# Identity products ahead of the matmuls of the inversion levels, in the recurrent part of a hybrid decoder step

## The chip, the cores and the metric

One core of one Trainium2 chip runs the whole program. The metric is the device time of one execution in microseconds. TensorE's clock has two levels here, 1.2 and 2.4 GHz; the profile gives what was granted as a share of the full one, so 0.50 is 1.2 GHz and 1.00 is 2.4 GHz.

## What is computed

The reference is one inference step of one decoder layer, for a prompt of 1024 tokens and 8 samples of 4 tokens. One input projection feeds two groups of heads: a sparse-attention group, and a recurrent (RWKV-7) group of 8 heads of 64 channels. Both outputs go through an output projection, a layer norm, a gated feed-forward part with a short convolution, and a second layer norm. What the change touches lies in the recurrent group, whose core is this scan over tokens:

```python
def step(S, inp):
    r_t, w_t, k_t, v_t, kk_t, a_t = inp
    sa = jnp.einsum('bhij,bhj->bhi', S, -kk_t)
    S = (S * w_t[:, :, None, :] + sa[..., None] * (kk_t * a_t)[:, :, None, :]
         + v_t[..., None] * k_t[:, :, None, :])
    return S, jnp.einsum('bhij,bhj->bhi', S, r_t)
```

The identity products that the change adds enter no result: each is overwritten by the next product into the same bank.

## The kernel before, in words

The kernel is written engine by engine. TensorE (PE), VectorE (DVE), ScalarE (ACT), GpSimd (POOL) and the sync engine (SP) each have an instruction stream of their own, and semaphores order them. The eight PSUM banks are used in rotation: plan_banks writes out the whole sequence of bank jobs, job n lies in bank n % 8, and open_bank makes PE wait until job n - 8 has been read by ACT or DVE. wait_job lets a reader wait for PE, and emptied waits until a bank has been read.

The scan over tokens is done in chunks of 64 tokens. The prompt's recurrent work is cut into eight items (item i is a pair of heads, i // 2, and a half of the prompt, i % 2). In each item a unit lower triangular 64x64 matrix is inverted for every head and chunk. That is done in place in XI, by doubling: level 0 is taken from the scores themselves, and levels 1 to 5 follow, each in two steps.

- level_products (step "lp", line 1084 before): for level l, 16 small products of the masked scores AL with the changed rows of XI into two banks ("p"), and four transposes of XI into a third ("t", line 1103, L1103). ACT copies them out, to PP (L1450) and TI (L1452).
- level_update (step "lx"): 16 small products of TI and PP into two banks ("x"). DVE subtracts them from XI (L1673).

So lp waits for DVE's L1673 of the level before, and lx waits for ACT's L1450 and L1452: every level is one round through three engines. The sequence of all steps of the recurrent part is written out by hand in RW_PERIOD, which rw_order turns into one list for all engines. In a period, items in different phases share PE: levels 1 and 2 of an item stand at the end of one period ("lp", "a", 1 and so on), levels 3, 4 and 5 at the start and in the middle of the next ("lp", "b", 3). Between them stand steps of other items, such as "ch" (one product that carries the state on, read by DVE's L1699), "zg" and "bo" (128x512 products), "tl" (transposes, L1042), "sm" and "am" (scores), "wz", "gh", "ry". DVE has a long row of operations of its own after level 3's update: "fin" and "fo" (L1637 to L1719). Item 0 runs beside the work for the samples, whose steps begin with z ("zgate", "zsquare", "zbo", "ztl", "zload"). In the last periods nothing new comes in, so item 7 has few steps of other items beside it.

Every matmul of a helper mm is line 2641 (L2641) in the profile, and has two records there when its operands are f32; a transpose has one.

Of the kernel before, what the change touches and what calls it, by code (L numbers as in the profile page):

```python
# [25 lines left out]
P = 128  # L26
# [197 lines left out]
def sample_banks(b, kind, g):  # L224
# [8 lines left out]
    if kind == "sheads":  # L233
# [20 lines left out]
RW_SAMPLE = {(2, "lp", 3): ("zexp", "zbo"), (2, "lx", 3): ("zfin",), (2, "bo"): ("ztl",), (2, "bon"): ("zsm",), (2, "fin", 2): ("zload",), (2, "tl", 1): ("za2",),  # L254
             (2, "tl", 3): ("zx",), (2, "sm", 1): ("zwt",), (2, "am"): ("zws",), (2, "xi"): ("zy",), (2, "bv"): ("zst",), (2, "lp", 1): ("zcen",),
             (3, "bo"): ("zout",), (2, "gh"): ("zvar",), (2, "exp", 0): ("zrstd",), (3, "lx", 3): ("zfo",), (3, "tl", 1): ("zmxl",)}


def rw_order():
# [216 lines left out]
def step_kernel(nc, i, o):  # L476

    ctx = ExitStack()
    with ctx:
# [64 lines left out]
        def con(name, *shape):  # L544
            at, n = CONST_AT[name]
            a = CON[:, at:at + n]
            if len(shape) == 2:
                return a.rearrange("p (a b) -> p a b", b=shape[1])
            return a

        IDN, CMASK, REP, SELS = con("ident"), con("cmask"), con("rep"), con("sels")
# [109 lines left out]
        def open_bank(pe, name):  # L661

            n = plan.number(name)
            if n >= 8:
                pe.wait_ge(freed[plan.by[n - 8]], plan.nth[n - 8])
            return banks[n % 8]
# [6 lines left out]
        def emptied(eng, name):  # L673

            n = plan.number(name)
            eng.wait_ge(freed[plan.by[n]], plan.nth[n])
# [251 lines left out]
        def changed(a, l):  # L928

            return a.rearrange("p (n x m) -> p n x m", x=2, m=1 << l)[:, :, 1, :]  # L930
# [77 lines left out]
        def rw_tensor(pe, mm, out_halves):  # L1008
# [60 lines left out]
            def bv(i):  # L1069
# [8 lines left out]
                        last = mm(b[s, D * n:D * n + D], sm[s, n, 2, :], tlq[s, k, 0, D * h:D * h + D], True, True)  # L1078
                last.then_inc(filled, 1)

            def level_products(i, l):
                x, al = XI[i % 2], AL[i % 2][l % 2]
                if l == 1:
                    pe.wait_ge(xi_ready, i + 1)
                else:
                    emptied(pe, ("x", i, l - 1, 1))
                if l < 5:
                    pe.wait_ge(al_ready[i % 2], 4 * (i // 2) + l)
                else:
                    emptied(pe, ("am", i, 1))  # L1090
                    al = AM[i % 2]
                bs = [open_bank(pe, ("p", i, l, m)) for m in range(2)]
                for w in range(4):
                    for e in range(2):
                        for m in range(2):
                            rows, cols = (BOTH[m], BOTH[e]) if l < 5 else (slice(D * m + 32, D * m + D), slice(D * e, D * e + 32))
                            last = mm(bs[m][cols, 32 * w:32 * w + 32], al[rows, 2 * w + e, 0:(C if l < 5 else 32)],
                                      changed(x[rows, 2 * w + e, :], l), True, True)
                            if (w, e) == (3, 1):
                                last.then_inc(filled, 1)  # L1100
                b = open_bank(pe, ("t", i, l))
                for w in range(4):
                    last = nc.tensor.transpose(b[:, P * w:P * w + P], flat(x[:, 2 * w:2 * w + 2, :]), IDN)  # L1103
                last.then_inc(filled, 1)

            def level_update(i, l):
                ti, pp = TI[i % 2], PP[i % 2]
                emptied(pe, ("p", i, l, 1))
                emptied(pe, ("t", i, l))
                bs = [open_bank(pe, ("x", i, l, e)) for e in range(2)]  # L1110
                for w in range(4):
                    for m in range(2):
                        for e in range(2):
                            rows = BOTH[e] if l < 5 else slice(D * e, D * e + 32)
                            last = mm(bs[e][BOTH[m], 32 * w:32 * w + 32], ti[rows, w, m, :], pp[rows, m, w, :], True, True)
                            if (w, m) == (3, 1):
                                last.then_inc(filled, 1)
# [241 lines left out]
            def zvar(_):  # L1359
                emptied(pe, ("zcen", 0))  # L1360
                channel_sums("zvar", 0, ONES2, flat(ZSQ), P)

            steps = {"gate": gate, "ss": ss, "bo": bo, "tl": tl, "sm": score_products, "am": am, "bv": bv, "lp": level_products,
                     "lx": level_update, "wz": wz, "gh": gh, "ry": ry, "ch": ch, "y": y, "cen": cen, "var": var, "zg": zg, "out": out,
                     "zgate": zgate, "zsquare": zsquare, "zbo": zbo, "ztl": ztl, "zsm": zsm, "za2": za2, "zx": zx, "zwt": zwt,
                     "zws": zws, "zy": zy, "zst": zst, "zcen": zcen, "zvar": zvar, "zload": zload, "zout": zout}
# [1957 lines left out]
```

## Time and profile before

| what | us |
|---|---|
| three runs | 1596.76, 1604.92, 1611.58 |
| their median | 1604.92 |
| the profiled execution, its own time | 1603.67 |
| its span, first to last instruction | 1601.9 |
| around the span | 1.77 |
| mean granted TensorE clock | 0.971 of full |

How to read it: the durations below come from the profiled execution, so sums are made against 1603.67 us. The recurrent part takes from about 530 to about 834 us of the span.

### The profile page before, as it was taken

Reading aid. Unit: us, or ns where it says so; the run is one execution under the profiler, and the core shown is the slowest. Engines: PE = TensorE matmul, PEld = TensorE weight load, DVE = VectorE, ACT = ScalarE, POOL = GpSimd, SP = SyncE. Lnnn points to the kernel's source line nnn. Section 1 sums busy time; section 2 is a strip of 40 time slices with the busy share of each in tenths; the row PEclk is TensorE's granted clock in tenths of the full one; section 3 lists DMA queues with packets and bytes.
Section 4 is the critical chain, followed back from the end, with each engine's and each line's share of the span. In section 5 each row is a group of like instructions: output and inputs, shape, how many; then the busy total and the mean of one; then the engine's idle time right before and its main releaser. Section 6 shows DMA issues by size and latency. Waiting matters only on the chain.

```text
span 1601.9 us, 40922 instructions
## 1 busy us (share of the span) xinstructions
PE 1523.0 (95%) x17379; PEld 1187.9 (74%) x17379; DVE 1124.9 (70%) x2445; ACT 722.4 (45%) x1286; POOL 256.0 (16%) x180
## 2 busy tenths in 40 slices
PE   6999999998999888999979999999999999999998
PEld 4586666664577666776758967888888888888887
DVE  3699999997877757777532989988888885000056
ACT  4743333114589646776462135555555554311200
POOL 2433211002221111111123000000000002322100
PEclk9999999997999899998789999999999999999999
DMA  8223122235340302110232210111222223711001
GB/s 298 71 80 134 33 74 81 80 105 191 131 137 21 74 23 62 37 56 18 69 124 80 111 52 27 65 69 54 80 87 88 81 81 130 308 63 54 27 31 79
DMA packets 53934, 138.75 MB, mean 87 GB/s; under 512 B 17658, under 2 KB 24570, under 8 KB 46426
## 3 DMA queue, kind: packets, MB, share of 16 engines
q1 hardware_dynamic: 52666, 135.10, 24.4%
q8 instruction: 138, 2.26, 0.6%
q0 software_dynamic: 1088, 1.05, 0.2%
q14 instruction: 42, 0.34, 0.1%
HBM read 106.41 MB, written 29.72 MB: 85 GB/s over the span
## 4 chain that ended last, share of the span: by engine, by line
PE 83%; DVE 10%; ACT 4%; issue 3%; DMA 1%; SPq 0%; DVEq 0%; ACTq 0%
PE bank L2641 78%; PE bank L2808 1%; PE bank L1103 1%; DVE arena L2302 1%; PE bank L1042 1%; DVE arena L3024 1%; DVE arena L3152 1%; DVE arena L2336 1%; DMA arena<-oht 1%; PE bank L2005 0%; ACT arena L1452 0%; PE bank L2824 0%; ACT arena L2956 0%; ACT arena L2949 0%; DVE arena L1673 0%
## 5 line engine op out<-in xcount | busy, mean ns | idle before, releaser
L2641 PE MATMUL bank<-arena 128*128 128x256 f16 (+14 forms) x16640 | 1432.3, 278 | 66.0 <-issue 12.7
L2641 PEld LDWEIGHTS bank<-arena 128*128 128x128 f16 (+8 forms) x16640 | 1106.7, 119 | 388.1 <-issue 110.7
L3064 DVE TENSOR_SCALAR_CACHE_REDUCE arena<-arena 128x384 bf16<-128x384 f32 (+6 forms) x231 | 196.9, 917 | 1.2
L3195 POOL TENSOR_TENSOR arena<-arena 128x2048 f16<-128x2048 f32 x32 | 130.3, 4073 | 405.9 <-ACT arena L2851 394.2
L2850 ACT ACTIVATE arena<-arena 128x2048 f16<-128x2048 f32 x32 | 61.0, 1906 | 160.6 <-PE bank L2641 132.9
L2867 ACT ACTIVATE arena<-bank 128x352 f32<-128x352 f32 x72 | 33.1, 462 | 183.6 <-PE bank L2641 183.6
L2496 POOL COPY arena<-arena 128x2 f32<-128x2 f32 x22 | 22.4, 1019 | 426.6 <-DVE arena L2436 326.7
L2467 DVE COPY arena<-bank 128x256 f32<-128x256 f32 x4 | 1.7, 424 | 121.5 <-PE bank L2641 121.5
L2159 ACT ACTIVATE arena<-arena 128x1024 f16<-128x1024 f32 x76 | 65.9, 937 | 35.8 <-DVEq L2327 35.8
L2214 ACT ACTIVATE arena<-bank 128x264 f32<-128x264 f32 x114 | 43.4, 389 | 79.3 <-PE bank L2641 79.3
L2336 DVE SCALAR_TENSOR_TENSOR arena<-arena 128x1024 f16<-128x1024 f32 x76 | 77.7, 1086 | 0.0
L1849 POOL TENSOR_TENSOR arena<-arena 128x512 f32<-128x512 f32 x32 | 40.9, 1288 | 223.8 <-ACT arena L1441 121.8
L3224 POOL TENSOR_TENSOR arena<-arena 128x512 f32<-128x512 f32 (+1 forms) x32 | 38.5, 1205 | 181.4 <-DVE arena L3152 110.1
L2851 ACT ACTIVATE arena<-arena 128x2048 f32<-128x2048 f32 x32 | 60.7, 1898 | 0.0
L3152 DVE CUSTOM_DVE_ANT_0 arena<-bank,arena 128x256 f32<-128x256 f32 (+1 forms) x144 | 52.0, 418 | 8.2 <-PE bank L2641 7.8
L2476 DVE SCALAR_TENSOR_TENSOR arena<-bank,arena 128x512 f32<-128x512 f32 (+2 forms) x24 | 13.0, 553 | 60.0 <-PE bank L2641 60.0
L2956 ACT ACTIVATE arena<-arena 128x128 f32<-128x128 f32 (+7 forms) x64 | 48.9, 770 | 0.8 <-DVE arena L3157 0.8
L2428 DVE SCALAR_TENSOR_TENSOR arena<-bank,arena 128x264 f32<-128x264 f32 x38 | 16.2, 432 | 39.3 <-PE bank L2641 20.1
L2808 PE MATMUL bank<-arena 128*128 128x128 f32 x288 | 38.3, 277 | 2.4 <-ACT arena L2956 1.2
L2263 DVE SCALAR_TENSOR_TENSOR arena<-bank,arena 128x256 f32<-128x256 f32 (+1 forms) x36 | 14.4, 419 | 34.4 <-PE bank L2641 34.3
L2148 ACT ACTIVATE arena<-arena 128x2048 f32<-128x2048 f32 x19 | 36.2, 1903 | 0.0
L2808 PEld LDWEIGHTS bank<-arena 128*128 128x128 f32 x288 | 33.0, 143 | 3.4 <-ACT arena L2956 1.6
(291 smaller groups left out, 1418.9 us busy)
## 6 DMA issues: line engine op xcount, KB each, us to landing
arena<-slabs SPq DMA_DIRECT2D x53, 1024.0 KB, 5.0
arena<-kcache SPq DMA_DIRECT2D x32, 256.0 KB, 4.2
arena<-vcache SPq DMA_DIRECT2D x32, 256.0 KB, 5.1
prw<-arena SPq DMA_DIRECT2D x42, 176.0 KB, 1.9
hd<-arena SPq DMA_DIRECT2D x11, 528.0 KB, 2.7
arena<-xt SPq DMA_DIRECT2D x8, 528.0 KB, 11.4
x1d<-arena SPq DMA_DIRECT2D x8, 512.0 KB, 2.6
arena<-x1d SPq DMA_DIRECT2D x1, 4096.0 KB, 19.3
```

Of the source, the lines that this page charges most:

```text
L1849: pool.tensor_tensor(AL[i % 2][l % 2], AM[i % 2], bc(ML[:, l - 1, :], 8), ALU.mult).then_inc(al_ready[i % 2], 1)
L2159: ins = act.activation(UWH[f % 2][:, 512 * c0:512 * c1], up_source(f, g), ACT.Copy)
L2214: act.activation(dst[:, TC * n:TC * n + TC], bank((name + "up", f, n))[:, 0:TC], ACT.Copy, scale=UN).then_inc(part_read, 1)
L2336: dve.scalar_tensor_tensor(UWL[f % 2][:, s], up_source(f, g), 1.0, UWH[f % 2][:, s], ALU.mult, ALU.subtract).then_inc(uw_lo if g < 3 else ...
L2641: return nc.tensor.matmul(out, lhsT, rhs, start=start, stop=stop, skip_group_check=True)
L2808: last = nc.tensor.transpose(b[:, P * n:P * n + P], PB[:, u % 2, h2, P * k:P * k + P], IDN)
L2850: act.activation(WH[r].rearrange("p a b -> p (a b)"), STG[s], ACT.Copy, scale=WSC).then_inc(slab_hi, 1)
L2851: act.activation(STG[s], STG[s], ACT.Copy, scale=WSC).then_inc(slab_scaled, 1)
L2956: act.activation(PB[:, u % 2, h2, 0:P * (j + 1)], PB[:, u % 2, h2, 0:P * (j + 1)], ACT.Exp, scale=-1.0, bias=NMX[:, n:n + 1], accum_out=SU ...
L3064: last = dve.tensor_scalar(junk, a, s, None, op, ALU.add, accum_out=cnt[:, k:k + 1])
L3152: ins = dve.tensor_tensor_reduce(PB[:, u % 2, h2, k0:k0 + kn], b[:, c:c + kn], m, -(D ** -0.5), 3.0e38, ALU.add, ALU.min, MXC[:, r, n:n + 1])
L3195: pool.tensor_tensor(WL[r].rearrange("p a b -> p (a b)"), STG[s], WH[r].rearrange("p a b -> p (a b)"), ALU.subtract).then_inc(slab_lo, 1)
```

## The change

Two helpers and a table are added. busy_products issues n products of the 128x128 f32 identity IDN with itself into the first 128 columns of a bank. level_products and level_update first open their banks (before, they did so after their other waits), then issue such products into the first of the two, and only then wait for the data of the level. The tables say how many: for item 0, BUSY_FIRST gives 3, 4, 4 and 3 in levels 1 to 4, in lp and in lx alike, 28 in all. For items 1 to 7, BUSY_SCORES gives 3 ahead of lp of level 3 and 2 ahead of lp of level 4, and BUSY_UPDATES 4 ahead of lx of level 3, 9 an item and 63 in all. Together there are 91 products. The streams of DVE, ACT, POOL and SP hold the same operations in the same order.

```diff
+BUSY_SCORES, BUSY_UPDATES, BUSY_FIRST = {3: 3, 4: 2}, {3: 4}, {1: 3, 2: 4, 3: 4, 4: 3}
...
+            def busy_products(b, n):
+
+                for _ in range(n):
+                    mm(b[:, 0:P], IDN, IDN, True, True)
+
             def level_products(i, l):
+                bs = [open_bank(pe, ("p", i, l, m)) for m in range(2)]
+                busy_products(bs[0], BUSY_FIRST.get(l, 0) if i == 0 else BUSY_SCORES.get(l, 0))
                 x, al = XI[i % 2], AL[i % 2][l % 2]
                 if l == 1:
                     pe.wait_ge(xi_ready, i + 1)
...
-                bs = [open_bank(pe, ("p", i, l, m)) for m in range(2)]
...
             def level_update(i, l):
                 ti, pp = TI[i % 2], PP[i % 2]
+                bs = [open_bank(pe, ("x", i, l, e)) for e in range(2)]
+                busy_products(bs[0], BUSY_FIRST.get(l, 0) if i == 0 else BUSY_UPDATES.get(l, 0))
                 emptied(pe, ("p", i, l, 1))
                 emptied(pe, ("t", i, l))
-                bs = [open_bank(pe, ("x", i, l, e)) for e in range(2)]
```

How PE's order changes is seen at two places. The first is levels 3 and 4 of an item other than item 0, before. 64x32 x16 is an lp or lx, 128x128 x4 at L1103 the transposes of lp, 64x64 x2 a "ch", 128x512 x2 "zg" and "bo". Each mm counts once here.

```order
L2641 MATMUL bank<-arena 64x32 x32
L1103 MATMUL bank<-arena 128x128 x4
L2641 MATMUL bank<-arena 64x64 x2
L2641 MATMUL bank<-arena 64x32 x16
L2641 MATMUL bank<-arena 64x64 x2
L2641 MATMUL bank<-arena 64x32 x16
L1103 MATMUL bank<-arena 128x128 x4
L2641 MATMUL bank<-arena 128x512 x2
```

The same place now (the lines have moved: L2641 is L2651, L1103 is L1112):

```order
L2651 MATMUL bank<-arena 64x32 x16
L2651 MATMUL bank<-arena 128x128 x3
L2651 MATMUL bank<-arena 64x32 x16
L1112 MATMUL bank<-arena 128x128 x4
L2651 MATMUL bank<-arena 64x64 x2
L2651 MATMUL bank<-arena 128x128 x4
L2651 MATMUL bank<-arena 64x32 x16
L2651 MATMUL bank<-arena 64x64 x2
L2651 MATMUL bank<-arena 128x128 x2
L2651 MATMUL bank<-arena 64x32 x16
L1112 MATMUL bank<-arena 128x128 x4
L2651 MATMUL bank<-arena 128x512 x2
```

The 128x128 rows at L2651 are new, between lx of level 2 and lp of level 3, ahead of lx of level 3, and ahead of lp of level 4; nothing else has moved.

The second place is item 0, levels 2 and 3, before. Each 128x128 at L2641 is a step of the samples ("zsquare", then "zbo").

```order
L1103 MATMUL bank<-arena 128x128 x4
L2641 MATMUL bank<-arena 128x128
L2641 MATMUL bank<-arena 64x32 x32
L1103 MATMUL bank<-arena 128x128 x4
L2641 MATMUL bank<-arena 128x128
L2641 MATMUL bank<-arena 64x32 x32
L1103 MATMUL bank<-arena 128x128 x4
```

And now:

```order
L1112 MATMUL bank<-arena 128x128 x4
L2651 MATMUL bank<-arena 128x128 x5
L2651 MATMUL bank<-arena 64x32 x16
L2651 MATMUL bank<-arena 128x128 x4
L2651 MATMUL bank<-arena 64x32 x16
L1112 MATMUL bank<-arena 128x128 x4
L2651 MATMUL bank<-arena 128x128 x5
L2651 MATMUL bank<-arena 64x32 x16
L2651 MATMUL bank<-arena 128x128 x3
L2651 MATMUL bank<-arena 64x32 x16
L1112 MATMUL bank<-arena 128x128 x4
```

A row of x5 is the samples' product and four identity products behind it, which stand between that product and lx.

## Rows read from the trace of the kernel before

**Rows 1.** The page: granted clock in 40 slices, and the chain by engine

```profile
PEclk9999999997999899998789999999999999999999
...
PE 83%; DVE 10%; ACT 4%; issue 3%; DMA 1%; SPq 0%; DVEq 0%; ACTq 0%
```

**Rows 2.** Low-clock stretches: window, us, busy us (count) of PE, PEld, DVE, ACT, POOL, clock

```profile
536.90:540.30 3.40, 3.40 (x61) 3.10 (x58) 0.70 (x3) 2.14 (x7) 1.26 (x2) 0.51 0.42 93
547.10:557.40 10.30, 8.62 (x144) 6.26 (x143) 8.94 (x22) 5.12 (x16) 0.00 (x0) 0.51 0.01 3
...
728.00:734.70 6.70, 6.33 (x49) 3.42 (x47) 6.52 (x13) 1.30 (x4) 0.00 (x0) 0.50 0.01 2
...
789.40:803.00 13.60, 12.53 (x205) 9.78 (x199) 5.42 (x15) 4.69 (x10) 0.00 (x0) 0.50 0.39 142
sum 54.20, PE 49.76 PEld 34.44 DVE 33.93 ACT 17.68 POOL 1.26; mean PE 6.22 PEld 4.30 DVE 4.24 ACT 2.21 POOL 0.16
```

**Rows 3.** The same view by period, from lx of level 3 to the next item's

```profile
633.08:664.35 31.27, 27.28 (x754) 21.22 (x755) 23.59 (x53) 21.43 (x49) 5.04 (x4) 1.00 0.15 46
...
695.75:727.33 31.58, 28.87 (x755) 22.40 (x755) 23.46 (x52) 21.44 (x49) 5.04 (x4) 0.95 0.14 46
727.33:758.74 31.41, 29.67 (x754) 22.38 (x755) 23.36 (x50) 21.43 (x49) 5.05 (x4) 0.89 0.02 4
...
788.95:803.58 14.63, 13.56 (x230) 10.81 (x232) 5.42 (x15) 5.14 (x11) 0.00 (x0) 0.53 0.40 146
```

**Rows 4.** Timeline of PE, item 2: start, us, operation [idle before <-releaser]

```profile
631.09 0.67 PE L2641 MATMUL bank<-arena 64*64 64x32 f32 x32 [0.58 <-DVE arena L1673]
...
633.08 0.81 PE L2641 MATMUL bank<-arena 64*64 64x32 f32 x36 [0.47 <-ACT arena L1452]
634.33 0.67 PE L2641 MATMUL bank<-arena 64*64 64x32 f32 x32 [0.44 <-DVE arena L1673]
...
641.74 1.09 PE L1042 MATMUL bank<-arena 128*128 128x128 f32 x8
```

**Rows 5.** Timeline of PE, item 5, the same steps

```profile
727.33 0.88 PE L2641 MATMUL bank<-arena 64*64 64x32 f32 x36 [0.79 <-ACT arena L1452]
728.58 1.08 PE L2641 MATMUL bank<-arena 64*64 64x32 f32 x32 [0.37 <-DVE arena L1673]
729.59 1.11 PE L1103 MATMUL bank<-arena 128*128 128x128 f32 x4
...
736.35 1.09 PE L1042 MATMUL bank<-arena 128*128 128x128 f32 x8
```

**Rows 6.** Chain that ended last, item 0: start us, us, what

```profile
535.40 3.49 PE bank L2641 x70
...
539.94 1.07 PE bank L2641 x2
...
551.17 1.08 PE bank L2641 x32
552.25 1.04 PE bank L1103 x4
553.29 3.57 PE bank L2641 x66
```

**Rows 7.** Chain in item 2, and groups by form (count | busy us, mean ns)

```profile
631.76 0.60 PE bank L1103 x4
...
641.81 1.02 PE bank L1042 x8
...
L2641 PE MATMUL bank<-arena 128*128 128x128 f32 x8 | 2.2, 357 | 1.0 <-DVE arena L1755 1.0
```

**Rows 8.** Chain, item 7

```profile
791.54 1.04 PE bank L1103 x4
792.58 3.00 PE bank L2641 x35
...
800.23 3.32 PE bank L2641 x32
```

## The prediction

> **What bounds the kernel now.** I read the page first. The chain is 83% PE, and the row of the granted clock shows that PE has its full clock but for a few slices [rows 1]. So I looked for the low clock itself, in short windows over the recurrent part. It stands at 0.50, that is 1.2 GHz, in eight stretches of 54.20 us in sum [rows 2]: one early in item 0, one of 10.30 us in the middle of item 0, one in the samples' work, then one each in items 3 to 6 behind lx of level 3, and one of 13.60 us in item 7. At 2.4 GHz at most half of 54.20 us, 27 us, could go, if every low microsecond were PE streaming on the chain. The third view, by period, shows that most are not: item 2, at full clock, takes 31.27 us from lx of level 3 to the next, and periods with a low stretch take 31.58 and 31.41 us [rows 3]. Six low microseconds cost tenths of one there, since DVE is busy 6.52 of the 6.70 us [rows 2] with its own row of operations and PE waits for it at the end. Where the chain is PE itself it is otherwise: in item 0 from 551.17 on [rows 6], and in item 7, where PE is busy 13.56 of 14.63 us [rows 3, 8].
>
> What PE did before a fall is short work with gaps: in item 5 it was idle 0.79 us before lx of level 3, ran 0.88 us of 64x64 tiles, was idle 0.37 us, and ran at half speed from then (1.08 us where item 2 has 0.67) [rows 4, 5]. Item 2 had the same steps with gaps of 0.47 and 0.44 us and no fall. So the engine is near the point at which the clock is withdrawn, and a few full-array products could keep it.
>
> **Price of an identity product.** The trace has no such product, but it has four 128x128 products on a full array in the samples' steps, and they make eight records [rows 7]; so one is two records. Eight records of 128 columns back to back take 1.02 us with the last one's way out (about 0.17 us), so each streams 0.107 us [rows 7]. One product is 0.21 us, three are 0.64, four 0.85, two 0.43; at 1.2 GHz double. The 91 are 19.4 us at full clock, which bounds the cost from above if none were hidden; from below it is nothing.
>
> **Items 1 to 7, what is hidden.** A gap in the timeline is counted from the end of the last record, whose way out of the array the next may overlap, so there is 0.17 us more room than it says. Ahead of lp of level 3: 0.64 in 0.58 + 0.17 us [rows 4], hidden beside DVE's L1673. Ahead of lp of level 4: 0.43 in 0.44 + 0.17, hidden. Ahead of lx of level 3: 0.85 in 0.79 + 0.17, hidden behind ACT's L1452 in items 3 to 6 [rows 5], but in 0.47 + 0.17 it is 0.2 us late in item 2 [rows 4], and in items 1 and 7, which look the same. DVE's row waits for it, so this is on the chain: **+0.6 us**. The banks opened earlier were read long before (the job eight back is a level or a "ch" earlier), so the moved waits cost nothing; were one late, the products behind it would be late by their own length at most.
>
> **Items 3 to 6, what the clock gives.** From lx of level 3 to the second tl takes 8.66 us at full clock and 9.02 in item 5 [rows 4, 5]; by whole periods the difference is 0.14 and 0.31 us [rows 3]. I take 0.25 us for each of four: **-1.0 us**. What is late next is DVE's row, which no clock of PE shortens. Bounds: nothing, and 0.36 each, -1.4.
>
> **Item 0, the cost.** Here the products stand in other places. Three ahead of lp of level 1 stand in a stretch where the chain is PE [rows 6], already at low clock: between 0.64 and 1.28 us, and 0.64 because the stretch ends at 540.3 and what is pushed beyond it runs at full clock. Three ahead of lx of level 1, behind the 512-column product at 539.94: PE is late by 0.64 and DVE, busy until shortly after, by 0.5. Four ahead of lx of level 2, behind the samples' product that waited for DVE (the idle 1.0 us of its row in rows 7 lies before that product, and not before the four): DVE then waits 0.7 us more. Level 3's lp: 0.1. Level 4's lx lies in dense PE work: 0.64. The other eleven products, ahead of lp of levels 2 and 4 and lx of level 3, fall into waits and cost nothing. Sum **+2.6 us**; bounds: nothing, and 28 x 0.21 = 6.0.
>
> **Item 0, what the clock gives.** If it stays up from 547 on, only what is on the chain counts: lp of level 4 1.08 to 0.67, its transposes 1.04 to 0.60, and of the 3.57 us behind them, which are 512-column and small products, an estimated 1.6 [rows 4, 6, 7]. **-2.5 us**. The first stretch stays: its fall lies before the first added product. The stretch in the samples' work lies where nothing is added, and stays too.
>
> **Item 7.** If the clock stays up from 789.4: lp of level 4 gives 0.41 and its transposes 0.44 us [rows 4, 7, 8], the 3.00 us behind them an estimated 1.4 [rows 8]. Nothing is added at level 5, where PE has little but small tiles, and I expect the fall some 6 us later instead, so that the 3.32 us of wz stay as they are [rows 8]. **-2.3 us**. Held to the end, with about 1.6 of the 3.32 us and 1.3 in between, it would be -5.2.
>
> **Sum.** +0.6 - 1.0 + 2.6 - 2.5 - 2.3 = -2.6 us: 1603.67 becomes 1601.1 in an execution like the profiled one. That one lies 1.25 us below the median of the runs, 1604.92, so I predict a median of **1602.3 us**. The runs of before spread over 14.8 us; about 1%, 16 us, is what a measurement of this kernel can tell from no change.
>
> **A rule that speaks against it.** The row first: the fall in item 5 comes though no gap around it is longer than 0.79 us, and item 2 with gaps of 0.58 us has none [rows 4, 5]. The Trainium skill ("TensorE: Matmul & The Clock Gate", section "Why this matters for your kernels") says that clock drops come from idle gaps between bursts of matmuls, and puts these at lengths that no gap here reaches. By that rule alone the clock would not have fallen here, and products that fill such gaps would be pure cost, as in the second rival. The trace differs from it, since the clock does fall; whether added products keep it no run shown here tells.
>
> **Rivals.**
> First, the clock holds further: item 7 stays up to the end, -5.2 in place of -2.3, and the rest as above. 1599.4 us. For it: the fall there follows the same sparse steps as in items 3 to 6. Against: behind level 4 the low clock stayed through 3 us of busy PE at 792 [rows 8], so this work does not raise it.
>
> Second, slower: the clock falls where it fell before, because the chip does not take so few products for enough. Then only costs remain: +2.6 in item 0 with no gain, +0.6 at lx, and the two products ahead of lp of level 4 take 0.85 us at low clock against 0.37 + 0.17 us of room [rows 5], 0.3 late in five items, 1.5. Sum +4.7: 1609.6 us. It decides the sign once the clock is kept in less than about half of item 0's and item 7's stretches, whose gain, 4.8 us, has to pay for 3.2. For it: what is added is 1.9 us in a period of 31. Against: items 1 and 2 keep the clock with barely denser work.
>
> Third, the falls move instead of going, into dense PE work such as the nine microseconds of scores and transposes behind level 5, where a low stretch of 3.4 us costs its half, 1.7. Four of those are +6.8 with the costs of above and no gain in item 7: about 1613 us. For it: the stretches begin at moments that shift against the periods. Against: dense work shows no fall in any period.
>
> **How the numbers follow.** Forecast 0.47, first rival 0.22, second 0.23, third 0.05; 0.03 for anything else. The median of three runs itself moves by some 5 us, which is more than what separates the cases, so the range is their span with that on either side: 1599.4 less 7, and 1609.6 with a little: **1592 to 1611 us**. No case reaches 16 us either way; faster by over 1% would need more than half of the 27 us bound, slower nearly all the 19.4 us unhidden. So 0.03 faster, 0.94 within 1%, 0.03 slower, nearly all of which is for runs that scatter.
>
> **What would show it.** Right: the clock row shows low stretches of about 25 us in the recurrent part in place of 54; items 3 to 6 have 1.00 behind lx of level 3 and periods near 31.3; the transposes of level 4 take 0.66 us in items 0 and 7; item 0 loses at lx of levels 1 and 2 what it gains at level 4; item 7 falls again at level 5. Wrong: 0.50 at the same steps as before (second rival), 0.50 in the scores (third), or periods that get shorter by more than 0.4 us, which would mean that DVE's row is not what is late next.

## The result: slower by 0.43%, with less low clock

The change takes 1610.69 us (median of 22 runs, 1607.26 to 1620.94) beside 1604.1 us for before on the same chip (22 runs, 1593.03 to 1612.16). The ratio is 1.0043, 95% interval 1.0028 to 1.0058: 6.6 us slower. That is beyond the forecast of 1602.3 us and on the other side of before, though inside the 1% called "same" and just inside the range. Its profiled execution took 1607.27 us, span 1605.4 us, against 1603.67 and 1601.9. That is one of its two fastest executions, 3.4 us under its median, while that of before lies 0.4 us under its own: the two profiles show 3.5 of the 6.6 us.

The page first: the clock row and the chain, as in [rows 1].

```profile
PEclk9999999998999989999989999999999999999999
...
PE 83%; DVE 11%; ACT 3%; issue 2%; DMA 0%; SPq 0%; DVEq 0%; ACTq 0%
```

The clock row has lost the dents of before. The low stretches of the changed kernel, for [rows 2] (window, us, busy us and count of PE, PEld, DVE, ACT, POOL, then the granted clock):

```profile
535.20:538.60 3.40, 3.40 (x58) 3.06 (x54) 0.81 (x3) 1.48 (x4) 0.00 (x0) 0.52 0.39 86
575.40:582.20 6.80, 6.46 (x144) 5.04 (x144) 0.35 (x2) 0.78 (x2) 0.00 (x0) 0.54 0.02 6
593.90:604.10 10.20, 9.81 (x191) 8.74 (x191) 4.05 (x12) 4.85 (x10) 0.13 (x1) 0.54 0.01 3
709.60:713.00 3.40, 3.40 (x68) 3.07 (x69) 1.57 (x3) 1.77 (x7) 0.00 (x0) 0.57 0.03 5
818.70:829.00 10.30, 7.34 (x60) 5.16 (x61) 2.43 (x6) 1.04 (x2) 3.53 (x1) 0.52 0.15 45
sum 34.10, PE 30.40 PEld 25.07 DVE 9.21 ACT 9.93 POOL 3.66; mean PE 6.08 PEld 5.01 DVE 1.84 ACT 1.99 POOL 0.73
```

The identity products do what they were added for: 34.10 us of low clock are left, and the middle of item 0 and level 4 of items 3 to 6 have none. Before had a ninth stretch that [rows 2] do not list, 6.8 us from 816.7, so the sum to compare with is 61 us and not 54.20, and the last row here stands in the place of before's last two.

```profile
816.70:823.50 6.80, 3.74 (x48) 3.09 (x49) 2.24 (x6) 1.15 (x2) 0.00 (x0) 0.50 0.00 0
```

Yet the time went up. Where, is seen by cutting the recurrent part at the transposes of level 1 of each item. Before (same columns; the first row is the stretch ahead of item 0, the last runs from item 7 to the first f16 products of the later parts):

```profile
535.40:538.82 3.42, 3.42 (x72) 3.32 (x72) 2.20 (x5) 1.15 (x4) 0.51 (x1) 0.70 0.48 104
538.82:587.68 48.86, 43.91 (x1058) 33.10 (x1057) 26.70 (x62) 23.76 (x59) 7.12 (x6) 0.81 0.14 42
587.68:620.36 32.68, 27.25 (x775) 22.61 (x769) 26.66 (x59) 22.08 (x52) 5.56 (x4) 1.00 0.16 37
620.36:652.75 32.39, 27.82 (x759) 21.49 (x755) 23.10 (x52) 21.54 (x48) 5.04 (x4) 1.00 0.19 58
...
715.72:747.13 31.41, 29.67 (x759) 22.37 (x755) 23.41 (x52) 21.43 (x48) 5.05 (x4) 0.89 0.09 29
...
778.48:834.40 55.92, 44.61 (x869) 33.05 (x866) 21.13 (x55) 31.41 (x46) 11.93 (x5) 0.82 0.31 109
sum 299.00, PE 263.36 PEld 202.68 DVE 191.80 ACT 182.03 POOL 50.34; mean PE 29.26 PEld 22.52 DVE 21.31 ACT 20.23 POOL 5.59
```

The changed kernel, the same cuts:

```profile
533.81:538.86 5.05, 5.05 (x79) 4.62 (x79) 2.20 (x5) 1.48 (x4) 0.39 (x1) 0.66 0.43 95
538.86:585.80 46.94, 45.80 (x1113) 36.23 (x1106) 26.39 (x62) 23.61 (x58) 8.06 (x6) 0.93 0.14 41
585.80:622.76 36.96, 32.91 (x792) 27.85 (x786) 26.41 (x58) 22.22 (x52) 5.50 (x4) 0.86 0.12 30
622.76:654.51 31.75, 29.65 (x778) 23.41 (x773) 23.42 (x52) 21.51 (x48) 5.04 (x4) 1.00 0.20 62
654.51:686.88 32.37, 30.07 (x779) 23.59 (x773) 23.15 (x52) 21.57 (x48) 5.04 (x4) 1.00 0.15 47
686.88:720.00 33.12, 31.02 (x778) 24.62 (x773) 23.73 (x52) 21.43 (x48) 5.05 (x4) 0.95 0.14 42
720.00:751.62 31.62, 29.52 (x776) 23.29 (x773) 23.48 (x52) 21.43 (x48) 5.03 (x4) 1.00 0.10 29
...
783.01:837.90 54.89, 44.00 (x888) 32.14 (x886) 21.02 (x55) 32.36 (x47) 11.92 (x5) 0.91 0.34 123
sum 304.09, PE 276.44 PEld 218.65 DVE 191.42 ACT 183.40 POOL 51.08; mean PE 30.71 PEld 24.29 DVE 21.27 ACT 20.38 POOL 5.67
```

What lies behind these windows is 767.5 us in both, and what lies ahead is 1.59 us shorter in the changed kernel (533.81 for 535.40), in a part that the change does not touch. The recurrent part alone took 5.09 us more. The stretch ahead of item 0 and item 0 together: -0.29. Item 1: +4.28, with a low clock that the profiled execution of before has not. Items 2 to 6: 158.12 before, 160.25 now, +2.13, though now 0.99 of the clock is granted on average. Item 7 and the end: -1.03. PE is busy 13 us longer. Over all nine windows the low clock went from 61 to 34 us.

The price of the products shows in the timeline of the changed kernel's item 5, levels 3 and 4, beside [rows 4, 5] (start, us, operation, [idle before <-releaser]):

```profile
730.11 0.65 PE L1112 MATMUL bank<-arena 128*128 128x128 f32 x4
...
732.76 0.48 DVE L1683 TENSOR_TENSOR arena<-arena,bank 128x128 f32<-128x128 f32 x2 [1.36 <-PE bank L2651]
...
734.03 0.66 PE L1112 MATMUL bank<-arena 128*128 128x128 f32 x4
```

From the transposes of level 3 to those of level 4 it is 3.92 us at full clock. In item 2 of before, at full clock too, it is 3.24 (631.69 to 634.93: the start 634.33 of [rows 4] and 0.60). DVE waits 1.36 us for the update products where it waited 0.59. The four and the two products were priced as hidden but for 0.2 us; they cost 0.68. In item 2 of both kernels the update products start 1.94 us after the transposes of level 3 where it was 1.39, and the score products of level 4 start 1.38 us after them where it was 1.25.

By whole periods, cut as in [rows 3]:

```profile
634.94:667.31 32.37, 30.07 (x774) 23.59 (x773) 23.46 (x52) 21.67 (x49) 5.04 (x4) 1.00 0.15 45
667.31:698.93 31.62, 29.52 (x774) 23.29 (x773) 23.41 (x50) 21.33 (x49) 5.06 (x4) 1.00 0.15 45
...
732.04:763.67 31.63, 29.53 (x774) 23.29 (x773) 23.44 (x50) 21.44 (x49) 5.04 (x4) 1.00 0.02 4
```

Before had 31.27 us at full clock in item 2, and 31.41 to 31.58 with a low stretch in items 4 and 5. So item 2 pays 1.1 us, and the other two periods pay 0.35 us against a full-clock period for products that spare at most 0.1 to 0.3.

### The profile page after: what moved, and what is told of

Same layout as the page of the kernel before. It is cut to its first block, busy times and chain, and to the rows that moved or that the text cites. A ratio compares the mean times of both kernels' runs of the same rounds, so it can differ in the third digit from the quotient of the medians.

```text
span 1605.4 us, 41286 instructions
## 1 busy us (share of the span) xinstructions
PE 1534.3 (96%) x17561; PEld 1203.3 (75%) x17561; DVE 1124.3 (70%) x2445; ACT 722.7 (45%) x1286; POOL 256.9 (16%) x180
## 4 chain that ended last, share of the span: by engine, by line
PE 83%; DVE 11%; ACT 3%; issue 2%; DMA 0%; SPq 0%; DVEq 0%; ACTq 0%
PE bank L2651 79%; PE bank L2818 1%; DVE arena L2312 1%; PE bank L1112 1%; DVE arena L3034 1%; ACT arena L2966 1%; PE bank L1045 1%; DVE arena L2346 1%; DMA arena<-oht 0%; ACT arena L2959 0%; DVE arena L3162 0%; PE bank L2015 0%; PE bank L2834 0%; DVE arena L1729 0%; DVE arena L1647 0%
## 5 line engine op out<-in xcount | busy, mean ns | idle before, releaser
L2651 PE MATMUL bank<-arena 128*128 128x256 f16 (+14 forms) x16822 | 1446.8, 277 | 54.7 <-DVE arena L1709 12.9
L2651 PEld LDWEIGHTS bank<-arena 128*128 128x128 f16 (+9 forms) x16822 | 1124.8, 119 | 372.8 <-issue 111.4
L2273 DVE SCALAR_TENSOR_TENSOR arena<-bank,arena 128x256 f32<-128x256 f32 (+1 forms) x36 | 14.4, 418 | 34.4 <-PE bank L2651 34.3
L1683 DVE TENSOR_TENSOR arena<-arena,bank 128x128 f32<-128x128 f32 x80 | 19.2, 281 | 23.1 <-PE bank L2651 22.5
```

The lines of the kernel that those rows point to most:

```text
L2651: return nc.tensor.matmul(out, lhsT, rhs, start=start, stop=stop, skip_group_check=True)
```

## The experiments

Each kernel was timed beside before on the same chip; ratios have their 95% intervals.

**A copy of before**, for the yardstick.

> The kernel before under another name: the time against itself, and a second profiled execution. Theory D (the 0.36% of the moved waits is real): 1.000 within 0.0015 here. If it is scatter of the measurement, this one can be off by as much. The trace tells whether item 1 has a low stretch in other executions of the kernel before too: if yes, level 2 to level 3 of item 1 takes about 6.5 us, if no, 4.9.

1607.05 against 1607.0 us, ratio 1.0 [0.9979, 1.0021]. Its profile shows what was luck in the first one: its item 1, from 586.23 to 621.95, takes 35.72 us where the first profile of before has 32.68, and the period behind it 33.80.

```profile
586.23:621.95 35.72, 31.68 (x774) 26.26 (x769) 26.48 (x58) 22.11 (x52) 5.56 (x4) 0.81 0.13 31
621.95:655.75 33.80, 29.77 (x760) 23.31 (x755) 23.43 (x52) 21.57 (x48) 5.05 (x4) 0.90 0.19 59
```

Where the low clock falls is not fixed. In item 1 it costs 3 us, and in the dense scores behind level 4 or 5 it costs 1.5 us (3.4 us of it, 33.12 for 31.62) to 2.4 us (6.8 us of it, 33.80 for about 31.4); at level 3 or 4 it costs 0.1 to 0.3. Over many executions the time does go with it: a line through the 28 to 35 runs of before on each of four chips rises by 0.27 to 0.30 us for each us of low clock, taken from the mean granted clock of a run (correlation 0.80 to 0.93).

**The parts of the change.** Tables emptied, emptied but for item 0, emptied for item 0:

```diff
-BUSY_SCORES, BUSY_UPDATES, BUSY_FIRST = {3: 3, 4: 2}, {3: 4}, {1: 3, 2: 4, 3: 4, 4: 3}
+BUSY_SCORES, BUSY_UPDATES, BUSY_FIRST = {}, {}, {}                            # waits_only
+BUSY_SCORES, BUSY_UPDATES, BUSY_FIRST = {}, {}, {1: 3, 2: 4, 3: 4, 4: 3}      # item0_only
+BUSY_SCORES, BUSY_UPDATES, BUSY_FIRST = {3: 3, 4: 2}, {3: 4}, {}              # items_1_to_7
```

> The banks are opened early as in the change, and no product is added. If the products are the cause (theory A: every group of full-array products among 64x64 tiles costs its streams and a change of array shape on either side), this is the kernel before: within 2 us. If the moved waits are the cause (rival C), it is slower by the 5 to 7 us of the change.

> Only item 0's 28 products. Theory A: they cost 1.6 us up to lp of level 1 and win 1.8 us at level 4, so within 2 us of before, plus what the clock does in item 1. Rival B (the low clock that item 1 shows after the change, 4.6 us, comes from the phase that item 0's products shift, not from item 1's own): +4 to +5 us, with a low stretch at item 1's levels 2 to 4.

> Only the 63 products of items 1 to 7. Theory A: each item pays 0.2 to 0.6 us between its level 2 and level 4, seven of them 2 to 4 us, less up to 3 us in item 7: +0 to +2 us, with lp of level 3 to lp of level 4 at 3.9 us in every item and no low clock in items 3 to 6. Rival B: no cost but the moved low stretch, so the same as before when item 0 has none.

Measured 1.0036 [1.0018, 1.0055], 1.0031 [1.0012, 1.0050] and 1.0057 [1.0034, 1.0079]. The surprise is the first: with no product at all, only the banks opened ahead of the other waits, the kernel is as much slower as the whole change. Item 0's products add nothing on top of that, those of items 1 to 7 perhaps 0.2%, which the intervals leave open. Part of this may be low clock in other places: the runs of the kernel without products have 0.9687 of the clock on average beside 0.9718 for before, 10 us more at the low level, which by the line above is an estimated 3 of its 5.8 us.

**Other products.** Each product as four 64x64 tile products, so that the array keeps its shape; as two f16 products of 256 columns; and only two f32 products in a group, with none at level 1 and ahead of the updates of levels 2 and 4 of item 0:

```diff
-                    mm(b[:, 0:P], IDN, IDN, True, True)
+                    for e in range(2):                                        # tiles64
+                        for m in range(2):
+                            mm(b[e][BOTH[m], 0:P], IDN[BOTH[e], BOTH[m]], IDN[BOTH[e], :], True, True)
+                    for _ in range(2):                                        # f16_256
+                        mm(b[:, 0:2 * P], IDN.bitcast(F16)[:, 0:P], IDN.bitcast(F16), True, True)
...
+BUSY_SCORES, BUSY_UPDATES = {3: 2, 4: 2}, {3: 2}                              # hidden_pairs
+FIRST_SCORES, FIRST_UPDATES = {2: 2, 3: 2, 4: 2}, {3: 2}
```

> Each product is made as four 64x64 tiles of the identity (8 records into both opened banks), side by side in the array, so it streams as long as the full-array one, but no change of array shape lies before or behind a group. Theory A: lp of level 3 to lp of level 4 falls from 3.92 to about 3.6 us and the kernel is 2 to 3 us faster than with the change. Rival (the length of the streams alone counts): no difference from the change. If tiles keep the clock less than full-array products do, items 3 to 6 show low stretches again.

> Each product is made as two f16 products of 256 columns (IDN read as f16), two records that stream 0.107 us each like the f32 records. Theory A (what costs is the change between full array and tiles, and the number of records): the same 3.9 us from lp to lp as the change, the same time within 2 us. If the f32 form is what costs (its weight loads), the pitch falls from 0.126 to 0.107 us and a group of eight is 0.15 us shorter, 2 us in all.

> Two products in a group instead of three or four, and none where the chain is PE (levels 1 and 4's lx of item 0, lx of level 2): 4 in item 0's lp of levels 2 and 3, 2 in its lp of level 4 and 2 in its lx of level 3, 6 in each other item, 50 in all. Theory A prices a group of two at 0.15 + 3 x 0.126 + 0.2 = 0.73 us from the last small product to the next, against gaps of 0.80 us: nothing on the chain. So lp of level 3 to lp of level 4 is at most 3.6 us, and if the clock holds the kernel is 5 to 10 us faster than with the change and at or under the kernel before. If the moved waits are what costs, it stays 4 to 5 us above before.

1.0047 [1.0026, 1.0067], 1.0041 [1.0020, 1.0063] and 1.0034 [1.0009, 1.0060]. (Each group in item 0 has two products; the four named ahead are two groups together.) None of the three comes back to before. With tiles the profile has the full clock in all of items 2 to 6, and these take 159.8 us beside 158.1 of before. The score products of levels 3 and 4 then start 0.05 us after DVE's write in most items, where they start 0.27 and 0.18 us after it in the changed kernel. Yet the transposes of level 4 follow those of level 3 by 3.59 to 4.72 us in items 2 to 7, where the changed kernel has 3.92. The Trainium skill ("TensorEngine Tiling (Array Packing)", section "Key Properties") says that a change of the tiling mode drains TensorE; the tiles avoid that next to the levels' own products, and the time shows no gain, though an interval of 3 us on either side could hide one. The pairs keep the clock in item 1 (32.77 us from its transposes of level 1 to item 2's) and take 31.4 to 31.5 us for items 2 and 3, but items 4, 5 and 6 have a low stretch in their dense work and take 34.3, 34.2 and 33.6 us. All three keep the moved waits, which is what the next ones look at.

**Item 7 alone**, with before's waits elsewhere:

```diff
+                busy = 2 if i == NI - 1 and l in (3, 4, 5) else 0
+                if busy:
+                    bs = [open_bank(pe, ("p", i, l, m)) for m in range(2)]
+                    busy_products(bs[0], busy)
...
+                if not busy:
+                    bs = [open_bank(pe, ("p", i, l, m)) for m in range(2)]
```

> The waits stand as before everywhere but in item 7's levels 3 to 5, which get two products ahead of lp and of lx. In item 7 the chain is PE and nothing else is late, so theory A expects 3 us or more from a clock held up from 789 to 803 us, and no cost elsewhere: 2 to 4 us faster than before. If it takes more than this to hold the clock there, no difference.

1605.37 us, 0.9996 [0.9973, 1.0018]. The prediction gave this item 2.3 us, 5.2 in its first rival. The interval reaches from 4.3 us faster to 2.9 slower: it speaks against the 5.2, and leaves the 2.3 open.

**Which waits.** No product, and only some levels open their banks early:

```diff
+def busy(kind, i, l):
+    return 0 if kind == "lp" else None                      # waits_lp
+    return 0 if kind == "lx" else None                      # waits_lx
+    return 0 if kind == "lp" and l in (1, 2, 5) else None   # waits_lp_125
+    return 0 if kind == "lp" and l in (3, 4) else None      # waits_lp_34
...
             def level_products(i, l):
+                n = busy("lp", i, l)
+                if n is not None:
+                    bs = [open_bank(pe, ("p", i, l, m)) for m in range(2)]
```

> No product; only the level's score products open their two banks ahead of their other waits, at every level of every item. If the moved waits cost something in themselves, the 5 us of the kernel with all of them moved are here or in the kernel with the updates' waits moved, whole or split: 5 us and 0, or 2.5 us each. If that kernel's 0.36% was only the share of executions in which the low clock falls in dense work, both lie within 0.2% of before.

> No product; only the level's update products open their two banks ahead of their other waits. The same two theories: 5 us here and 0 with the score products' waits moved (or the reverse, or 2.5 us each), if the order of the waits costs; within 0.2% of before if it does not.

> No product; the score products of levels 1, 2 and 5 open their banks first, those of levels 3 and 4 wait as before. This is the part of the moved waits that stays bare in the change. In the trace of the kernel with all the score products' waits moved the late wait shows at levels 3 and 4 of items 1 to 7 and at levels 1 and 2 of item 1 only. Theory A (each bare moved wait costs 0.2 us where TensorE waits for it): +0.4 us, within 0.1% of before. Theory B (levels 1, 2 and 5 carry the 5 us between the change and the kernel that keeps the order): +0.2 to +0.35%.

> No product; only the score products of levels 3 and 4 open their banks first. Theory A: 14 starts later by 0.2 us each, 2.8 us or +0.17%; from the end of the vector engine's write to the start of the score products 0.26 us at levels 3 and 4 and 0.06 us at level 2 of item 1. Theory B: the same starts, but within 0.1% of before, as the rest of the period takes them up.

The score products' waits: 1.0031 [1.0010, 1.0052]. The updates': 1.0001 [0.9979, 1.0023]. Levels 1, 2 and 5: 1.0 [0.9982, 1.0018]. Levels 3 and 4: 1.0022 [1.0003, 1.0041]. So what the bare moved waits cost comes with the score products of levels 3 and 4. The timeline shows what they do there. Level 3 of item 3, before:

```profile
661.55 0.48 DVE L1673 TENSOR_TENSOR arena<-arena,bank 128x128 f32<-128x128 f32 x2 [0.16 <-PE bank L2641]
...
662.09 0.67 PE L2641 MATMUL bank<-arena 64*64 64x32 f32 x32 [0.58 <-DVE arena L1673]
```

The same place of the kernel with the score products' waits moved:

```profile
662.87 0.48 DVE L1692 TENSOR_TENSOR arena<-arena,bank 128x128 f32<-128x128 f32 x2
...
663.63 0.59 PEld L2660 LDWEIGHTS bank<-arena 64*64 64x64 f32 x32 [0.92 <-issue]
...
663.66 0.67 PE L2660 MATMUL bank<-arena 64*64 64x32 f32 x32 [0.83 <-DVE arena L1692]
```

DVE's last write ends at 662.03 and PE starts at 662.09, 0.06 us later; with the waits moved it ends at 663.35 and the first product starts at 663.66, 0.31 later (its weight load at 663.63). It is 0.25 to 0.31 at levels 3 and 4 of items 1 to 7, fourteen starts, and 0.05 to 0.06 at all of them in before. Fourteen times 0.2 is 2.8 us, within the 3.5 (0.5 to 6.6) that the levels 3 and 4 were measured to cost. But the periods do not show it. From the transposes of level 1 to the next item's, at full clock, with the waits moved at all score products; then at levels 1, 2 and 5 alone; then in the last kernel of this section, which has before's order here:

```profile
685.60:716.78 31.18, 27.14 (x759) 21.14 (x755) 23.75 (x52) 21.45 (x48) 5.04 (x4) 1.00 0.16 47
...
688.36:719.54 31.18, 27.14 (x759) 21.09 (x755) 23.75 (x52) 21.45 (x48) 5.05 (x4) 1.00 0.14 46
...
683.31:714.46 31.15, 27.37 (x761) 21.24 (x755) 23.76 (x52) 21.46 (x48) 5.05 (x4) 1.00 0.14 45
```

So the rest of the period takes two late starts up to within 0.03 us. The profile of the kernel with levels 3 and 4 moved is longer in two other periods, 35.13 and 34.04 us, each with a low stretch in its dense work. That the shifted starts bring such stretches on more often would fit, but one profile of a kernel does not show it: why the bare moved waits cost 0.2 to 0.4% stays open.

Why the starts are late is seen in the built program. Its waits ahead of these products, in the order in which PE meets them (level 3 of item 2; name of the semaphore and the value):

```
before   wait: freed_by_act 313 | wait: freed_by_act 314, al_ready_even 7 | on the matmul: freed_by_dve 246
moved    wait: freed_by_dve 246 | wait: al_ready_even 7, freed_by_act 314 | on the matmul: freed_by_act 313
```

freed_by_dve 246 is the late one, DVE's update of XI. The wait that the code names first ends up on the matmul itself. The third comes ahead of everything as a wait instruction, and the fourth and the second share another behind it. In before the late wait is the first named, so it is the last thing that PE meets. With the banks opened first it is the third, and stands in front of another wait instruction. The Trainium skill ("Perfetto Trace Analysis", section "Identifying Dependency Chains") says that an instruction that waits for several engines may get separate wait instructions ahead of it; the program agrees, and the starts above are 0.2 us later with the late wait in that place.

**The change with before's order where no product stands** (the same products in the same places):

```diff
+                n = busy("lp", i, l)
+                if n is not None:
+                    bs = [open_bank(pe, ("p", i, l, m)) for m in range(2)]
+                    busy_products(bs[0], n)
...
+                if n is None:
+                    bs = [open_bank(pe, ("p", i, l, m)) for m in range(2)]
```

> The kernel of the change with the same products in the same places, but the two banks are opened ahead of the other waits only where products stand; at levels without products TensorE waits in the order of before. Theory A (the moved waits carry the cost, as the kernel with the moved waits and no product took 0.36% more): the time falls from the change's 6.6 us over before to 1.5 to 2 us over it, 1606 to 1608 us. Theory B (the products carry it, by the 0.35 us that each group takes beyond its streams): it stays 5 to 7 us over before, 1610 to 1612 us, and item 1 still pays its early fall.

> The change itself, unaltered, so that it stands in one call with the kernels that hold parts of it. +0.3 to +0.55% if the first measurement held (1.0028 to 1.0058); if it comes to +0.15% or less, the difference between the change and the kernel that keeps the order was a matter of the executions.

1606.58 against 1606.58 us, 1.0012 [0.9992, 1.0032]; the unaltered change, measured a second time, 1610.78 against 1605.81, 1.0044 [1.0024, 1.0065]. The two intervals overlap by a little. In items 2 to 7 the two agree (3.92 us between the transposes of levels 3 and 4, but for one 4.18). They differ in item 1, where it is 3.92 with the order kept and 5.4 in the change. The change, from the stretch ahead of item 0 to the end of item 1, second profile:

```profile
536.66:541.71 5.05, 5.05 (x78) 4.62 (x79) 2.20 (x5) 1.48 (x4) 0.48 (x1) 0.66 0.46 96
541.71:588.74 47.03, 45.61 (x1115) 36.23 (x1107) 26.41 (x62) 23.61 (x58) 8.07 (x6) 0.93 0.14 41
588.74:625.65 36.91, 33.03 (x792) 27.91 (x787) 26.44 (x58) 22.22 (x52) 5.49 (x4) 0.86 0.12 30
```

With before's order kept:

```profile
537.32:584.40 47.08, 45.67 (x1113) 36.23 (x1107) 26.41 (x62) 23.61 (x58) 8.06 (x6) 0.93 0.14 42
584.40:617.46 33.06, 28.96 (x792) 24.38 (x787) 26.34 (x58) 22.10 (x52) 5.56 (x4) 1.00 0.13 32
```

Item 1 takes 36.9 us in both profiles of the change and 33.06 here, without a low clock. The runs fit that: the mean granted clock is 0.9788 over the 12 runs of the change and 0.9825 over the 12 of this kernel, which is 2 x 0.0037 x 1605 = 12 us less low clock, and item 1's low stretch is 10.2 us. That the moved waits at levels 1 and 2 of item 1 (6.76 in place of 6.56 us from the transposes of level 1 to those of level 2) bring the fall on is my reading and not shown. Against it: moved without products they cost nothing, before's copy has the fall too, and the kernel of pairs has moved waits at all levels and no fall in item 1.

**Products only where there is something to gain**, with before's waits elsewhere. In the second kernel the update also names its late wait, ACT's copy of the transposes, first:

```diff
+BUSY = {("lp", 0, 2): 2, ("lp", 0, 3): 2, ("lp", 0, 4): 2, ("lx", 0, 3): 2,
+        ("lp", 1, 2): 5, ("lp", 1, 3): 2, ("lp", 1, 4): 2, ("lx", 1, 3): 2}
...
             def level_update(i, l):
...
-                emptied(pe, ("p", i, l, 1))
                 emptied(pe, ("t", i, l))
+                emptied(pe, ("p", i, l, 1))                # items_0_and_1_t only
```

> Products only where the profiles show something to gain: two ahead of the score products of levels 2, 3 and 4 and of the update of level 3 in items 0 and 1, five ahead of the score products of level 2 of item 1; nothing and the waits of before elsewhere. If item 0 gains its 1.7 to 2.9 us and item 1 keeps the clock where it fell for some 14 us (a cost of 3 us), the kernel is 2 to 5 us faster than before, 1600 to 1603 us. If clearing low stretches gives nothing here either, as in items 3 to 6, it is within 1 us of before; if the low stretch moves into the dense work of items 2 or 3, it is 3 us slower.

> The kernel with products in items 0 and 1 alone, and the update products wait for the transposed operand (ScalarE's write, the one that comes last in the trace) in the place of the wait for the score copy, so that the late wait is the one that the first product itself carries. If the place of the late wait is worth 0.04 us (0.10 to 0.06 us from ScalarE's end to the start) at each of some 20 updates that TensorE waits for, 0.8 us less than without, 1599 us, 0.35 to 0.45% under before; the trace would show 0.06 us behind ScalarE's copy. If it is worth nothing, 0.36% under before again.

1600.19 us against 1606.58, 0.9964 [0.9948, 0.9981]; and 1597.74 against 1605.81, 0.9944 [0.9923, 0.9964] with the swap. Both beat before and the change. The windows of the second, cut as above:

```profile
539.24:542.94 3.70, 3.70 (x73) 3.60 (x73) 2.20 (x5) 1.43 (x4) 0.00 (x0) 0.64 0.43 95
542.94:588.12 45.18, 42.62 (x1075) 32.77 (x1073) 27.39 (x62) 23.52 (x59) 7.15 (x6) 0.92 0.14 43
588.12:620.73 32.61, 29.79 (x796) 25.01 (x791) 26.36 (x58) 21.89 (x52) 5.51 (x4) 1.00 0.16 37
620.73:652.17 31.44, 29.81 (x759) 22.53 (x755) 23.47 (x52) 21.45 (x48) 5.04 (x4) 0.89 0.19 59
652.17:683.31 31.14, 27.14 (x758) 21.06 (x755) 23.14 (x52) 21.46 (x48) 5.04 (x4) 1.00 0.15 47
...
776.50:829.60 53.10, 41.31 (x870) 29.77 (x868) 21.12 (x55) 32.38 (x47) 11.92 (x5) 0.90 0.35 126
sum 290.36, PE 256.70 PEld 198.96 DVE 192.57 ACT 182.84 POOL 49.80; mean PE 28.52 PEld 22.11 DVE 21.40 ACT 20.32 POOL 5.53
```

290.36 us beside 299.00: item 0 gains 3.7 us, the periods of items 1 to 6 gain 0.1 to 1.0 each, item 7 and the end gain 2.8, and the first row loses 0.3. The swap shows in its timeline: at item 3's update ACT's copy ends at 663.68 and PE starts at 663.73.

```profile
663.06 0.62 ACT L1474 ACTIVATE arena<-bank 128x512 f32<-128x512 f32 x1
...
663.73 0.81 PE L2663 MATMUL bank<-arena 64*64 64x32 f32 x36 [0.74 <-ACT arena L1474]
```

In [rows 4] it was 0.10 us (632.98 to 633.08). So the start comes 0.05 us earlier; what the swap is worth in the whole cannot be told, since the intervals of the two kernels overlap and the second has six runs. Only this one set of counts was run, and how much of the gain is item 1 was not separated.

## Why the prediction was wrong, point by point

The terms of the sum beside what the profiles showed (us, from the stretch ahead of item 0 on, each against the first profile of before; item 7 goes to the last instruction). The last column is before's copy, so it tells what moves without any change.

| term | forecast | change | change, second profile | before's copy |
|---|---|---|---|---|
| item 0 | +0.1 | -0.3 | -0.2 | -0.4 |
| item 1 | +0.2 | +4.3 | +4.2 | +3.0 |
| items 2 to 6 | -0.8 | +2.1 | +2.9 | +1.0 |
| item 7 | -2.1 | -1.0 | -1.7 | -1.3 |

**"Price of an identity product", 0.21 us, hidden in the gaps.** This is the step that failed for items 1 to 7. The gaps are as forecast, but four and two products cost 0.68 us at full clock between the transposes of levels 3 and 4 where 0.2 was given, and a period pays 0.35 (31.62 for 31.27) to 1.1 (32.37 in item 2). I had priced them as streams that need only their columns' time and could use the 0.17 us of the last record's way out. Yet the score products of level 3, given as hidden behind three products, start 0.27 us after DVE's write, and those of level 4, behind two, 0.18 us after it, where before has 0.06 at both; the update behind four starts 0.55 us later. The term was +0.6 for three items; the runs show at least 0.35 in each period.

**"Items 3 to 6, what the clock gives", -1.0 us.** The clock did come back behind lx of level 3, as forecast, to 1.00 in items 3, 5 and 6 and 0.95 in item 4 as a whole. The time did not: the periods of items 2 to 5, forecast near 31.3 us, have 31.6 and more, items 2 to 6 went from 158.12 to 160.25 us, and with tiles at full clock throughout to 159.8. The first view had said so, since periods with 6.8 and 3.4 low microseconds took 0.14 and 0.31 us longer [rows 3]; the error was to set that gain against a cost that was counted as nothing. One stretch of 3.4 us moved into the dense work at 709.60, where item 4 pays (33.12 us): that is the third rival's mechanism, to which I had given 0.05. It is in the second profile too (32.97 us in item 5) and in before's copy.

**"Item 0, the cost" +2.6 and "what the clock gives" -2.5.** The sum is right, +0.1 against -0.29 and -0.20 in the two profiles. Its parts are not: the three products ahead of lp of level 1 cost 1.63 us (5.05 for 3.42), not 0.64, and more than my upper end of 1.28, as they run wholly at the low clock. Part of it comes back at once, since before has 1.5 us of its low stretch behind 538.82 and the change has none there; what the clock gives in item 0 is larger by the rest. That the sum came out is luck in its parts.

**"Item 7", -2.3 us.** The stretch at 789 to 803 is gone and the clock holds past level 5 to 818.70, longer than forecast; the fall there is that of before at 816.7, which the prediction had not counted. From item 7 on it gives -1.0 and -1.7 us, not -2.3, let alone the -5.2 of the first rival, and before's copy, without any product, has -1.3 as well. So no gain of the clock in item 7 is shown; products in item 7 alone made no measurable difference.

**"The moved waits cost nothing".** Not borne out: bare, they cost 0.36%, in a way that stays open. I had asked only whether the bank was free by then, and not which wait PE meets last. In the change itself levels 3 and 4 carry products that take the banks' waits, so the late wait is again on the score matmul. With before's order kept where no product stands, 0.12% is left of the change's 0.43, with intervals that overlap by a little; in the profiles the difference is item 1, 3.9 us. So most of the 0.43% goes with the moved waits beside the products, though it is not shown by what path, and what the products cost in the periods is then nearly paid by items 0 and 1.

**Item 1, given 0.2 us.** The largest piece, +4.28 us against the profiled execution of before. Of it 3.0 is in before's copy as well (35.72 for 32.68). Of the eight profiles of kernels that have no product in items 0 and 1, before included, only two have item 1 at full clock (32.7 us); the others have 35.3 to 35.8. So the profiled execution of before was a favourable one in this place, and I had built the sum on it as if its low stretches were those of every run.

**The rivals.** The second rival had the right size, 1609.6 us, by luck, and the wrong mechanism: the clock did not fall where it fell before. In its place stand the same costs with the clock kept and worth little. Parts of the third came true.

The mean granted clock over the runs is about 0.971 for before and 0.979 for the change. The rule cited ahead (the Trainium skill, "TensorE: Matmul & The Clock Gate", "Why this matters for your kernels") would have the products be pure cost here; the trace differs, since they do keep the clock, but the time came out as the rule's side had it.

## What to carry over

Price a clock gain only where the engine itself is the chain: 27 us of low clock went from the recurrent part with the change and the time rose, while products in items 0 and 1 alone made the kernel 6 to 8 us faster. Products that fill a gap are not free at its edges, so put few of them, and only ahead of stretches where the clock counts. When several waits stand ahead of one instruction, name the late one so that it ends on the instruction itself, and look for it in the built program; but ask of each late start whether the rest of the period takes it up. And take a second profile of the kernel before: one execution's low stretches are a sample.

## What the runs showed that I had not expected

- A late wait that stands ahead of another wait instruction starts its matmul 0.25 to 0.31 us after the producer's end, one on the matmul itself 0.05 to 0.06 us. A full-clock period with two such late starts is as long as one without, 31.18 us.
- A kernel with 21 us less low clock in its mean run (0.9788 of the clock for 0.9723, in the second measurement of the change) is 0.44% slower. Between kernels the granted clock of a whole run is no measure of the time; between executions of one kernel it goes with it.
- Three f32 products of 128 columns at the low clock, between 64x64 tiles, lengthen PE's own chain by 1.63 us; the two records of one product stream in 0.43 us together at that clock, so three are 1.29.
- The low stretch in item 1 and those in the dense work come and go between executions of one program, at 1.5 to 3 us each. The runs of before's copy have 70 to 110 us of low clock; at 0.3 us for each that is an estimated 12 of the 15 us over which they spread.
